# A two-block transformer on one core: one host-ordered weight array, six landing slots shared with the low halves, and a straight load list

## The chip, the cores and the metric

One core of one Trainium2 chip. The metric is the device time of one execution in microseconds, the median of three runs.

## The reference

Two blocks run one after the other on 256 tokens of width 1024, all in float32. Only the parts that stream weights matter here.

```python
# first block: for each of 2 layers
mix = diff_moba_mixer(x, hy_w_in, ...)   # layer 0: h = x @ w_in (1024x3072), attention, @ w_out (1024x1024)
mix = gla_mixer(x, gla_w_in, ...)        # layer 1: h = x @ w_in (1024x3088), gated linear attention, @ w_out
x = layer_norm(ALPHA * x + mix, ...)
x = layer_norm(ALPHA * x + square(relu(x @ ffn_w1)) @ ffn_w2, ...)      # 1024x4096, 4096x1024
# second block: for each of 2 layers
x = x + attention(rmsnorm(x), w_qkv, w_o)          # layer 0; layer 1 is a pooling mixer
x = x + memory_cross_attention(rmsnorm(x), rmsnorm(mem), w_q, w_kv, w_o)
u = conv3(rmsnorm(x) @ w_up)                       # 1024x5632
x = x + (silu(u[..., :2816]) * u[..., 2816:]) @ w_down
```

## The kernel before

The weights are cut into 205 slabs of 1 MB (128 partitions x 2048 float32), used once each, in a fixed order. SyncE loads a slab into one of two landing slots (`raw`); ScalarE copies it to `wh` in the fp32r type (the high half), VectorE (for four slabs GpSimd) writes the remainder raw - wh to `wl` (the low half), and TensorE multiplies each slab three times: high x high, low x high, high x low. `wh` and `wl` are rings of four slots, and a slot is free when `slab_used` has counted its last matmul; a landing slot is free when `wl_ready` has counted its low half. ScalarE and VectorE do the splits in program order between the softmax, rotary, norm and activation work of the stages, three slabs ahead of TensorE. The activations live in SBUF throughout.

Of the kernel before, what the change touches and what calls it, by code (L numbers as in the profile page):

```python
# [24 lines left out]
P = 128  # L25
D = 1024
# [15 lines left out]
RAWS = 2  # L42
LOOKAHEAD = 3
CH = 512
# [72 lines left out]
QKV_COLS = [D, 0, CH]  # L117
QK_HEADS = [(16, 4), (0, 8), (8, 8)]
# [19 lines left out]
def build(nc, d):  # L138
    st, S = plan()
    out = d["out"]  # L140
    with ExitStack() as ctx:
# [7 lines left out]
        raw = sb("raw", [P, RAWS, SLAB])  # L149
        wh = sb("wh", [P, RING, SLAB], F32R)  # L150
        wl = sb("wl", [P, RING, SLAB], F32R)
# [76 lines left out]
        def slab_a(buf, slot):  # L228
            return buf[:, slot, :].rearrange("p (k n) -> p k n", n=CH)

        def slab_b(buf, slot):
            return buf[:, slot, :].rearrange("p (k n) -> p k n", n=T)

        def slab_dn(buf, slot):
            return buf[:, slot, :].rearrange("p (k n) -> p k n", n=D)
# [6 lines left out]
        raw_loaded = [sem(f"raw_loaded{i}") for i in range(RAWS)]  # L242
# [128 lines left out]
        @block.sync  # L371
        def _(sp):
            def load(s, src, view, i=None, step=0):
                if s >= RAWS:
                    sp.wait_ge(wl_ready, at(i, step, s - RAWS + 1))
                sp.dma_start(view(raw, s % RAWS), src).then_inc(raw_loaded[s % RAWS], 16)

            def kview(w):
                return w.rearrange("(k p) n -> p k n", p=P)

            def load_a(s, w, n0, i=None, step=0):
                for half in range(2):
                    load(s + half, kview(w)[:, 4 * half:4 * half + 4, bass.ds(n0, CH)], slab_a, i, step)

            def load_b(s, w, n0, i=None, step=0):
                load(s, kview(w)[:, :, bass.ds(n0, T)], slab_b, i, step)

            def load_dn(s, w, k0, i=None, step=0):
                load(s, kview(w)[:, bass.ds(k0, 2), :], slab_dn, i, step)

            def ffn(s0, w1, w2):
                load_b(s0, w1, 0)
                with sp.Fori(0, (SQ_GROUPS - 2) // 2) as i:
                    for j in (1, 2):
                        load_b(s0 + 2 * j - 1, w1, i * (2 * T) + j * T, i, 4)
                        load_dn(s0 + 2 * j, w2, i * 4 + 2 * (j - 1), i, 4)
                g = SQ_GROUPS - 1
                load_b(s0 + 2 * g - 1, w1, g * T)
                load_dn(s0 + 2 * g, w2, 2 * (g - 1))
                load_dn(s0 + 2 * g + 1, w2, 2 * g)  # L400

            def conv(s0, w1, w2):
                def group(g, i=None):
                    load_b(s0 + 3 * g - 1, w1, at(i, 4 * T, g * T), i, 12)
                    load_b(s0 + 3 * g, w1, at(i, 4 * T, D_FF2 + g * T), i, 12)
                    load_dn(s0 + 3 * g + 1, w2, at(i, 8, 2 * (g - 1)), i, 12)
                load_b(s0, w1, 0)
                load_b(s0 + 1, w1, D_FF2)
                with sp.Fori(0, (CV_GROUPS - 1) // 4) as i:
                    for g in range(1, 5):  # L410
                        group(g, i)
                for g in range(1 + (CV_GROUPS - 1) // 4 * 4, CV_GROUPS):
                    group(g)
                load_dn(s0 + 3 * CV_GROUPS - 1, w2, 2 * (CV_GROUPS - 1))

            sp.dma_start(X[:, :, :], d["x"][0].rearrange("(t p) d -> p t d", p=P)).then_inc(x_loaded, 16)
            for c, n0 in enumerate((0, 512, 1536, 2048, 1024, 2560)):
                load_a(st["hy_in"].s0 + 2 * c, d["hy_w_in"], n0)
            for c in range(2):
                load_a(st["hy_out"].s0 + 2 * c, d["hy_w_out"], c * CH)  # L420
            ffn(st["ffn0"].s0, d["ffn_w1"][0], d["ffn_w2"][0])
            s0 = st["gla"].s0
            load_b(s0, d["gla_w_in"], GLA_COLS - T)
            for j in range(4):
                load_b(s0 + 1 + j, d["gla_w_in"], j * T)
            for c in range(4):
                load_a(s0 + 5 + 2 * c, d["gla_w_in"], D + c * CH)
            for c in range(2):
                load_a(st["gla_out"].s0 + 2 * c, d["gla_w_out"], c * CH)
            ffn(st["ffn1"].s0, d["ffn_w1"][1], d["ffn_w2"][1])  # L430
            for l in range(2):
                for j in range(4):
                    load_b(st[f"mem{l}"].s0 + j, d["xattn_w_kv"][l], j * T)
                for c in range(2):
                    load_a(st[f"mem{l}"].s0 + 4 + 2 * c, d["xattn_w_kv"][l], D + c * CH)
                if l == 0:
                    for c in range(3):
                        load_a(st["qkv"].s0 + 2 * c, d["attn_w_qkv"], QKV_COLS[c])
                    for c in range(2):
                        load_a(st["wo"].s0 + 2 * c, d["attn_w_o"], c * CH)  # L440
                for j in range(4):
                    load_b(st[f"xq{l}"].s0 + j, d["xattn_w_q"][l], j * T)
                for c in range(2):
                    load_a(st[f"xo{l}"].s0 + 2 * c, d["xattn_w_o"][l], c * CH)
                conv(st[f"conv{l}"].s0, d["ffn_w_up"][l], d["ffn_w_down"][l])
            for t in range(TT):
                sp.wait_ge(xn_ready, xn_count("final", t))
                sp.dma_start(out[0, t * P:(t + 1) * P, :], xn[:, t, :]).then_inc(out_done, 16)
            sp.wait_ge(out_done, 16 * TT)
# [3 lines left out]
        def _(pool):  # L453
# [23 lines left out]
            def split(s):  # L477

                pool.wait_ge(wh_ready, s + 1)
                pool.wait_ge(wl_ready, s)  # L480
                nc.gpsimd.tensor_tensor(wl[:, s % RING, :], raw[:, s % RAWS, :], wh[:, s % RING, :].bitcast(F32), ALU.subtract)\
                    .then_inc(wl_ready, 1)
# [98 lines left out]
        def _(act):  # L581
# [7 lines left out]
            def split(s, i=None, dstep=0):  # L589

                if s >= S:
                    return
                act.wait_ge(raw_loaded[s % RAWS], at(i, 16 * dstep // RAWS, 16 * (s // RAWS + 1)))
                if s >= RING:
                    act.wait_ge(slab_used, at(i, dstep, s - RING + 1))
                nc.scalar.activation(wh[:, s % RING, :], raw[:, s % RAWS, :], ACT.Copy).then_inc(wh_ready, 1)  # L596
# [9 lines left out]
            def copy_a(stage, k, dst, i=None, nstep=0, base=0):  # L606

                s = stage.s0 + k[1]
                act.wait_ge(bank_ready, at(i, nstep, stage.r0 + k[0] + 1))
                nc.scalar.activation(dst(0), ps[base + 2 * (k[0] % 2)][:, :], ACT.Copy).then_inc(bank_free, 1)  # L610
                act.wait_ge(slab_used, at(i, 2 * nstep, s + 2))
# [71 lines left out]
            def ffn(name, base):  # L683
# [4 lines left out]
                def group(g, i=None):  # L688

                    up = s0 + 2 * g - 1 if g else s0  # L690
                    act.wait_ge(slab_used, at(i, 4, up + 1))
                    nc.scalar.activation(r[:, g % 2, :], ps[g % 2][:, :], ACT.Relu).then_inc(bank_free, 1)
                    act.wait_ge(hid_sq, at(i, 2, base + g + 1))
# [4 lines left out]
                with act.Fori(0, (SQ_GROUPS - 2) // 2) as i:  # L698
                    for g in (1, 2):
                        split(s0 + 2 * g - 1 + LOOKAHEAD, i, 4)  # L700
                        split(s0 + 2 * g + LOOKAHEAD, i, 4)
                        group(g, i)
                g = SQ_GROUPS - 1
# [53 lines left out]
            with act.Fori(0, 2) as i:  # L757
                for c in range(2):
                    split(g.s0 + 2 * c + LOOKAHEAD, i, 4)
                    split(g.s0 + 2 * c + 1 + LOOKAHEAD, i, 4)  # L760
                    copy_a(g, (c, 2 * c), lambda t: nat[:, t, bass.ds(i * 1024 + c * CH, CH)], i, 2)
            for c in (4, 5):
# [177 lines left out]
        def _(dve):  # L940
# [10 lines left out]
            def split(s, i=None, dstep=0):  # L951
# [4 lines left out]
                nc.vector.tensor_tensor(wl[:, s % RING, :], raw[:, s % RAWS, :], wh[:, s % RING, :].bitcast(F32), ALU.subtract)\  # L956
# [187 lines left out]
            def ffn(name, base):  # L1144
# [4 lines left out]
                def group(g, i=None):  # L1149
                    dve.wait_ge(bank_free, at(i, 2, stage.f0 + 4 + g + 1))  # L1150
                    nc.vector.tensor_tensor(h[:, g % 2, :], r[:, g % 2, :], r[:, g % 2, :], ALU.mult).then_inc(hid_sq, 1)
                    dve.wait_ge(hid_hi, at(i, 2, base + g + 1))
# [5 lines left out]
                with dve.Fori(0, (SQ_GROUPS - 2) // 2) as i:  # L1158
                    for g in (1, 2):
                        split(s0 + 2 * g - 1 + LOOKAHEAD, i, 4)  # L1160
                        split(s0 + 2 * g + LOOKAHEAD, i, 4)
                        group(g, i)
                g = SQ_GROUPS - 1
# [348 lines left out]
        def _(pe):  # L1512
# [21 lines left out]
            def chunk_a(stage, c, j, i=None, cstep=0, free=None, base=0, between=None):  # L1534


                for half in range(2):
                    s = stage.s0 + j + half
                    slab(s, i, 2 * cstep)
                    wa, wb = slab_a(wh, s % RING), slab_a(wl, s % RING)  # L1540
                    for t in range(TT):
                        if half == 0:
                            pe.wait_ge(bank_free, at(i, 2 * cstep, (stage.f0 if free is None else free) + 2 * c + t + 1))
# [491 lines left out]
```

## Time and profile before

| | us |
|---|---|
| median of three runs | 1413.38 (1412.26 to 1413.78) |
| profiled execution, span | 1409.8 |
| TensorE busy with matmuls | 1355.4 (96%) |
| VectorE busy | 871.6 (62%) |
| ScalarE busy | 661.7 (47%) |
| GpSimd busy | 110.3 (8%) |
| DMA moved | 233.42 MB, mean 166 GB/s, in 149326 packets |

The span is that of one profiled execution; the runs are timed apart from it. Engines work side by side, so their busy times overlap. The weight queue alone carries 144640 packets and 217.07 MB.

### The profile page before, as it was taken

Reading aid. Unit: us, or ns where it says so; the run is one execution under the profiler, and the core shown is the slowest. Engines: PE = TensorE matmul, PEld = TensorE weight load, DVE = VectorE, ACT = ScalarE, POOL = GpSimd, SP = SyncE. Lnnn points to the kernel's source line nnn. Section 1 sums busy time; section 2 is a strip of 40 time slices with the busy share of each in tenths; the row PEclk is TensorE's granted clock in tenths of the full one; section 3 lists DMA queues with packets and bytes.
Section 4 is the critical chain, followed back from the end, with each engine's and each line's share of the span. In section 5 each row is a group of like instructions: output and inputs, shape, how many; then the busy total and the mean of one; then the engine's idle time right before and its main releaser. Section 6 shows DMA issues by size and latency. Waiting matters only on the chain.

```text
span 1409.8 us, 20784 instructions
## 1 busy us (share of the span) xinstructions
PE 1355.4 (96%) x8456; PEld 1195.9 (85%) x8456; DVE 871.6 (62%) x936; ACT 661.7 (47%) x777; POOL 110.3 (8%) x146
## 2 busy tenths in 40 slices
PE   8978999999999999999997999999999999999997
PEld 5866899997987899999884788899999998899996
DVE  3767755556577755555577554776666544676664
ACT  3454444444743444444553352655555442555552
POOL 2031100000131100000113000100000100000000
PEclk9999999999999999999998999999999999999999
DMA  7650655555452565553741052565556452366551
GB/s 236 202 210 30 210 196 191 179 184 174 155 170 95 197 206 188 197 181 120 230 173 60 31 194 90 174 206 188 188 197 211 165 163 77 120 211 208 179 179 60
DMA packets 149326, 233.42 MB, mean 166 GB/s; under 512 B 3992, under 2 KB 103568, under 8 KB 149264
## 3 DMA queue, kind: packets, MB, share of 16 engines
q1 hardware_dynamic: 144640, 217.07, 46.6%
q0 software_dynamic: 4336, 14.77, 3.1%
q8 instruction: 44, 0.72, 0.2%
q10 hardware_dynamic: 288, 0.72, 0.1%
q14 instruction: 18, 0.15, 0.0%
HBM read 231.49 MB, written 1.05 MB: 165 GB/s over the span
## 4 chain that ended last, share of the span: by engine, by line
PE 81%; DVE 8%; DMA 4%; ACT 4%; issue 2%; POOL 1%; POOLq 0%; SPq 0%; DVEq 0%; ACTq 0%
PE ps L1598 13%; PE ps L1603 13%; PE ps L1599 13%; PE ps L1617 7%; PE ps L1618 7%; PE ps L1619 7%; PE ps L1550 3%; DMA raw<-in_hy_w_in 3%; PE ps L1552 3%; PE ps L1551 3%; DVE wl L956 2%; PE ps L1577 2%; PE ps L1579 2%; PE ps L1578 2%; PE ps L1777 2%; ACT wh L596 2%
## 5 line engine op out<-in xcount | busy, mean ns | idle before, releaser
L956 DVE TENSOR_TENSOR wl<-raw,wh 128x2048 fp32r<-128x2048 f32 x201 | 461.0, 2296 | 290.9 <-ACT wh L596 290.7
L596 ACT ACTIVATE wh<-raw 128x2048 fp32r<-128x2048 f32 x205 | 392.1, 1915 | 270.6 <-PE ps L1603 90.0
L1598 PE MATMUL ps<-xh,wh 128*128 128x256 f32 x1544 | 380.0, 284 | 3.0 <-DVE xl L969 2.3
L1599 PE MATMUL ps<-xh,wl 128*128 128x256 f32 x1544 | 378.7, 283 | 0.0
L1598 PEld LDWEIGHTS ps<-xh,wh 128*128 128x128 f32 x1544 | 295.9, 192 | 6.5 <-issue 4.3
L1599 PEld LDWEIGHTS ps<-xh,wl 128*128 128x128 f32 x1544 | 296.1, 192 | 2.1 <-issue 0.2
L1603 PE MATMUL ps<-xl,wh 128*128 128x256 f32 x1544 | 216.7, 283 | 0.0
L1603 PEld LDWEIGHTS ps<-xl,wh 128*128 128x128 f32 x1544 | 199.2, 192 | 0.0
L1617 PE MATMUL ps<-wh,hh 128*128 128x512 f32 x432 | 168.8, 391 | 0.4 <-DVE hl L1153 0.4
L1618 PE MATMUL ps<-wl,hh 128*128 128x512 f32 x432 | 168.7, 390 | 0.0
L1619 PE MATMUL ps<-wh,hl 128*128 128x512 f32 x432 | 168.1, 389 | 0.0
L1550 PE MATMUL ps<-wh,xh 128*128 128x512 f32 x272 | 107.5, 395 | 5.3 <-DVE wl L956 2.8
L1552 PE MATMUL ps<-wh,xl 128*128 128x512 f32 x272 | 106.0, 390 | 0.0
L1551 PE MATMUL ps<-wl,xh 128*128 128x512 f32 x272 | 105.9, 390 | 0.0
L1619 PEld LDWEIGHTS ps<-wh,hl 128*128 128x128 f32 x432 | 81.1, 188 | 17.3
L1617 PEld LDWEIGHTS ps<-wh,hh 128*128 128x128 f32 x432 | 81.3, 188 | 16.2 <-issue 0.6
L1618 PEld LDWEIGHTS ps<-wl,hh 128*128 128x128 f32 x432 | 81.3, 188 | 14.9
L717 ACT ACTIVATE arena<-ps,cw 128x256 f32<-128x256 f32 x88 | 44.8, 560 | 98.4 <-PE ps L1603 98.4
L1177 DVE SCALAR_TENSOR_TENSOR arena<-ps,cw,arena 128x255 f32<-128x255 f32 x88 | 38.5, 478 | 71.9 <-ACT arena L717 71.9
L474 POOL TENSOR_SCALAR rstd<-var 128x1 f32<-128x1 f32 (+2 forms) x32 | 11.3, 354 | 877.9 <-ACT xn L626 404.0
L603 ACT ACTIVATE xh<-ps 128x512 fp32r<-128x512 f32 x64 | 34.1, 596 | 94.0 <-PE ps L1525 94.0
L969 DVE TENSOR_TENSOR xl<-ps,xh 128x512 fp32r<-128x512 f32 x64 | 40.7, 685 | 46.3 <-ACT xh L603 46.3
(212 smaller groups left out, 1499.3 us busy)
## 6 DMA issues: line engine op xcount, KB each, us to landing
raw<-in_ffn_w SPq DMA_DIRECT2D x64, 1024.0 KB, 5.2
raw<-in_ffn_w_up SPq DMA_DIRECT2D x44, 1024.0 KB, 5.1
raw<-in_ffn_w_down SPq DMA_DIRECT2D x22, 1024.0 KB, 5.0
raw<-in_xattn_w_kv SPq DMA_DIRECT2D x16, 1024.0 KB, 5.3
raw<-in_gla_w_in SPq DMA_DIRECT2D x13, 1024.0 KB, 5.3
raw<-in_hy_w_in SPq DMA_DIRECT2D x12, 1024.0 KB, 5.2
raw<-in_xattn_w_q SPq DMA_DIRECT2D x8, 1024.0 KB, 5.5
raw<-in_xattn_w_o SPq DMA_DIRECT2D x8, 1024.0 KB, 5.2
```

The source lines that it names most:

```text
L596: nc.scalar.activation(wh[:, s % RING, :], raw[:, s % RAWS, :], ACT.Copy).then_inc(wh_ready, 1)
L717: ins = nc.scalar.activation(dst[:, a, :], bank2(bank)[:, a, :], ACT.Identity, scale=cw[:, l, 1, bass.ds(f, 1)], bias=cw[:, l, 3, bass.ds( ...
L956: nc.vector.tensor_tensor(wl[:, s % RING, :], raw[:, s % RAWS, :], wh[:, s % RING, :].bitcast(F32), ALU.subtract)\
L1550: nc.tensor.matmul(o, xh[:, kt, ts], wa[:, k, :], start=(kt == 0), stop=False)
L1551: nc.tensor.matmul(o, xh[:, kt, ts], wb[:, k, :], start=False, stop=False)
L1552: ins = nc.tensor.matmul(o, xl[:, kt, ts], wa[:, k, :], start=False, stop=(kt == KT - 1))
L1598: nc.tensor.matmul(o, wa[:, kt, cs], xh[:, kt, :], start=(kt == 0), stop=False)
L1599: nc.tensor.matmul(o, wb[:, kt, cs], xh[:, kt, :], start=False, stop=False)
L1603: ins = nc.tensor.matmul(o, wa[:, kt, cs], xl[:, kt, :], start=False, stop=(kt == KT - 1))
L1617: nc.tensor.matmul(o, hh[:, par, k, ts], wa[:, k, cs], start=False, stop=False, skip_group_check=True)
L1618: nc.tensor.matmul(o, hh[:, par, k, ts], wb[:, k, cs], start=False, stop=False, skip_group_check=True)
L1619: ins = nc.tensor.matmul(o, hl[:, par, k, ts], wa[:, k, cs], start=False, stop=last and k == 1, skip_group_check=True)
```

## The change

The host now cuts all streamed weights into slabs in the order of their use and stacks them as one array `w_slabs` (205 x 128 x 2048), so that each partition's 8 KB of a slab lie in one piece; the kernel before cut them on the chip, out of 13 arrays, in pieces of 1 KB (256 columns), 2 KB (512) or 4 KB (1024). `raw` is now another name for the memory of `wl`: six slots in which a slab lands and over which its low half is then written. `wl` and `raw` together had six slots before as well. A load waits until TensorE has used the slab six before it, no longer for the split of the slab two before it. SyncE's list has no loops. Because slots now repeat every 12 slabs (the ring of four for `wh` and of six for `wl`), the loops of the squared-ReLU feed-forward stages on ScalarE, VectorE and TensorE have bodies of six groups instead of two, run twice, with two more groups written out; the loops over the first projection are written out in full on ScalarE and TensorE.

```diff
 RING = 4
-RAWS = 2
+LOWS = 6
 LOOKAHEAD = 3
+TURN = 12
...
-        raw = sb("raw", [P, RAWS, SLAB])
         wh = sb("wh", [P, RING, SLAB], F32R)
-        wl = sb("wl", [P, RING, SLAB], F32R)
+        wl = sb("wl", [P, LOWS, SLAB], F32R)
+        raw = nc.alloc_sbuf_tensor_at("raw", [P, LOWS, SLAB], F32, offset=nc.sbuf_base - 4 * LOWS * SLAB)
...
+        def pair(s, n):
+            return [v.rearrange("p (k n) -> p k n", n=n) for v in (wh[:, s % RING, :], wl[:, s % LOWS, :])]
...
         @block.sync
         def _(sp):
-            def load(s, src, view, i=None, step=0):
-                if s >= RAWS:
-                    sp.wait_ge(wl_ready, at(i, step, s - RAWS + 1))
-                sp.dma_start(view(raw, s % RAWS), src).then_inc(raw_loaded[s % RAWS], 16)
-            def kview(w):
-                return w.rearrange("(k p) n -> p k n", p=P)
-            def load_a(s, w, n0, i=None, step=0):
-                for half in range(2):
-                    load(s + half, kview(w)[:, 4 * half:4 * half + 4, bass.ds(n0, CH)], slab_a, i, step)
...
+            def load(s):
+                if s >= LOWS:
+                    sp.wait_ge(slab_used, s - LOWS + 1)
+                sp.dma_start(raw[:, s % LOWS, :], d["w_slabs"][s]).then_inc(raw_loaded[s % LOWS], 16)
             sp.dma_start(X[:, :, :], d["x"][0].rearrange("(t p) d -> p t d", p=P)).then_inc(x_loaded, 16)
+            for s in range(S):
+                load(s)
...
 # ScalarE, split
-                act.wait_ge(raw_loaded[s % RAWS], at(i, 16 * dstep // RAWS, 16 * (s // RAWS + 1)))
+                act.wait_ge(raw_loaded[s % LOWS], at(i, 16 * dstep // LOWS, 16 * (s // LOWS + 1)))
                 if s >= RING:
                     act.wait_ge(slab_used, at(i, dstep, s - RING + 1))
-                nc.scalar.activation(wh[:, s % RING, :], raw[:, s % RAWS, :], ACT.Copy).then_inc(wh_ready, 1)
+                nc.scalar.activation(wh[:, s % RING, :], raw[:, s % LOWS, :], ACT.Copy).then_inc(wh_ready, 1)
...
 # VectorE, split
-                nc.vector.tensor_tensor(wl[:, s % RING, :], raw[:, s % RAWS, :], wh[:, s % RING, :].bitcast(F32), ALU.subtract)\
+                nc.vector.tensor_tensor(wl[:, s % LOWS, :], raw[:, s % LOWS, :], wh[:, s % RING, :].bitcast(F32), ALU.subtract)\
                     .then_inc(wl_ready, 1)
...
 # TensorE, feed-forward stage (ScalarE and VectorE alike)
-                with pe.Fori(0, (SQ_GROUPS - 2) // 2) as i:
-                    for g in (1, 2):
+                n = (SQ_GROUPS - 2) // (TURN // 2)
+                with pe.Fori(0, n) as i:
+                    for g in range(1, 1 + TURN // 2):
                         up(g, i)
                         down(g - 1, i)
+                for g in range(1 + n * TURN // 2, SQ_GROUPS - 1):
+                    up(g)
+                    down(g - 1)
...
 # TensorE, first projection
-            with pe.Fori(0, 3) as i:
-                for c in range(2):
-                    chunk_a(st["hy_in"], c, 2 * c, i, 2)
+            for c in range(6):
+                chunk_a(st["hy_in"], c, 2 * c)
...
 # host
+def slabs(a):
+    def cols(w, n0):
+        return [w[:, n0:n0 + T].reshape(KT, P, T)]
+    def chunk(w, n0):
+        return [w[k:k + 4 * P, n0:n0 + CH].reshape(4, P, CH) for k in (0, 4 * P)]
+    def rows(w, g):
+        return [w[g * T:(g + 1) * T].reshape(2, P, D)]
...
+    return np.stack([w.transpose(1, 0, 2).reshape(P, SLAB) for w in out])
```

## Rows read from the trace of the kernel before

**Rows 1.** The page: busy times, the chain by engine, weight loads to landing.

```profile
PE 1355.4 (96%) x8456; PEld 1195.9 (85%) x8456; DVE 871.6 (62%) x936; ACT 661.7 (47%) x777; POOL 110.3 (8%) x146
...
PE 81%; DVE 8%; DMA 4%; ACT 4%; issue 2%; POOL 1%; POOLq 0%; SPq 0%; DVEq 0%; ACTq 0%
...
raw<-in_hy_w_in SPq DMA_DIRECT2D x12, 1024.0 KB, 5.2
```

**Rows 2.** TensorE's waits, whole span: in total us, times, longest us.

```profile
PE ps L1751 <- ACT arena L673: 11.0, 6, 6.9
PE ps L1751 <- DVE arena L1099: 8.8, 4, 6.4
...
PE ps L1550 <- DVE wl L956: 2.8, 4, 1.1
```

**Rows 3.** Timeline of ScalarE, 70 to 125 us: start, length, instruction, idle before.

```profile
91.26 1.91 ACT L596 ACTIVATE wh<-raw 128x2048 fp32r<-128x2048 f32 x1 [2.70 <-DMA raw<-in_hy_w_out]
93.08 0.35 ACT L673 ACTIVATE arena<-ps,nb 128x128 f32<-128x128 f32 x1
```

More of the change, by code:

```diff
@@ L117 @@
 QKV_COLS = [D, 0, CH]
+STREAMED = ["hy_w_in", "hy_w_out", "ffn_w1", "ffn_w2", "gla_w_in", "gla_w_out", "xattn_w_kv", "attn_w_qkv", "attn_w_o", "xattn_w_q",
+            "xattn_w_o", "ffn_w_up", "ffn_w_down"]
 QK_HEADS = [(16, 4), (0, 8), (8, 8)]
@@ L226, in bank4 @@
             return ps[b][:, :].rearrange("p (a t) -> p a t", t=P)
[L228 to L235, printed above, removed]
+        def pair(s, n):
+            return [v.rearrange("p (k n) -> p k n", n=n) for v in (wh[:, s % RING, :], wl[:, s % LOWS, :])]
         def two(v, s):
             return v.rearrange("p h (n a s) -> p (h n) a s", a=2, s=s)
-        raw_loaded = [sem(f"raw_loaded{i}") for i in range(RAWS)]
+        raw_loaded = [sem(f"raw_loaded{i}") for i in range(LOWS)]
         wh_ready = sem("wh_ready")
@@ L385, in load_b @@
[L385 to L414, printed above, removed]
@@ L416, in _ @@
-            sp.dma_start(X[:, :, :], d["x"][0].rearrange("(t p) d -> p t d", p=P)).then_inc(x_loaded, 16)
-            for c, n0 in enumerate((0, 512, 1536, 2048, 1024, 2560)):
-                load_a(st["hy_in"].s0 + 2 * c, d["hy_w_in"], n0)
-            for c in range(2):
[L420 to L445, printed above, removed]
+            def load(s):
+                if s >= LOWS:
+                    sp.wait_ge(slab_used, s - LOWS + 1)
+                sp.dma_start(raw[:, s % LOWS, :], d["w_slabs"][s]).then_inc(raw_loaded[s % LOWS], 16)
@@ L480, in split @@
                 pool.wait_ge(wl_ready, s)
-                nc.gpsimd.tensor_tensor(wl[:, s % RING, :], raw[:, s % RAWS, :], wh[:, s % RING, :].bitcast(F32), ALU.subtract)\
+                nc.gpsimd.tensor_tensor(wl[:, s % LOWS, :], raw[:, s % LOWS, :], wh[:, s % RING, :].bitcast(F32), ALU.subtract)\
                     .then_inc(wl_ready, 1)
@@ L604, in prep, with copy_a @@
                             .then_inc(xh_done, 1)
-            def copy_a(stage, k, dst, i=None, nstep=0, base=0):
+            def copy_a(stage, k, dst, base=0):
                 s = stage.s0 + k[1]
-                act.wait_ge(bank_ready, at(i, nstep, stage.r0 + k[0] + 1))
+                act.wait_ge(bank_ready, stage.r0 + k[0] + 1)
                 nc.scalar.activation(dst(0), ps[base + 2 * (k[0] % 2)][:, :], ACT.Copy).then_inc(bank_free, 1)
-                act.wait_ge(slab_used, at(i, 2 * nstep, s + 2))
+                act.wait_ge(slab_used, s + 2)
                 nc.scalar.activation(dst(1), ps[base + 2 * (k[0] % 2) + 1][:, :], ACT.Copy).then_inc(bank_free, 1)
@@ L690, in group @@
                     up = s0 + 2 * g - 1 if g else s0
-                    act.wait_ge(slab_used, at(i, 4, up + 1))
+                    act.wait_ge(slab_used, at(i, TURN, up + 1))
                     nc.scalar.activation(r[:, g % 2, :], ps[g % 2][:, :], ACT.Relu).then_inc(bank_free, 1)
-                    act.wait_ge(hid_sq, at(i, 2, base + g + 1))
+                    act.wait_ge(hid_sq, at(i, TURN // 2, base + g + 1))
                     nc.scalar.activation(hh[:, g % 2, :, :].rearrange("p k t -> p (k t)"), h[:, g % 2, :], ACT.Copy).then_inc(hid_hi, 1)
@@ L697, in ffn @@
                 group(0)
-                with act.Fori(0, (SQ_GROUPS - 2) // 2) as i:
-                    for g in (1, 2):
-                        split(s0 + 2 * g - 1 + LOOKAHEAD, i, 4)
-                        split(s0 + 2 * g + LOOKAHEAD, i, 4)
+                n = (SQ_GROUPS - 2) // (TURN // 2)
+                with act.Fori(0, n) as i:
+                    for g in range(1, 1 + TURN // 2):
+                        split(s0 + 2 * g - 1 + LOOKAHEAD, i, TURN)
+                        split(s0 + 2 * g + LOOKAHEAD, i, TURN)
                         group(g, i)
+                for g in range(1 + n * TURN // 2, SQ_GROUPS - 1):
+                    splits(stage, 2 * g - 1, 2 * g + 1)
+                    group(g)
                 g = SQ_GROUPS - 1
@@ L756, in _ @@
             nat = ar(A_NAT, TT, 3072)
[L757 to L762, printed above, removed]
+            for c in range(6):
                 splits(g, 2 * c, min(2 * c + 2, 11))
@@ L1149, in group @@
                 def group(g, i=None):
-                    dve.wait_ge(bank_free, at(i, 2, stage.f0 + 4 + g + 1))
+                    dve.wait_ge(bank_free, at(i, TURN // 2, stage.f0 + 4 + g + 1))
                     nc.vector.tensor_tensor(h[:, g % 2, :], r[:, g % 2, :], r[:, g % 2, :], ALU.mult).then_inc(hid_sq, 1)
-                    dve.wait_ge(hid_hi, at(i, 2, base + g + 1))
+                    dve.wait_ge(hid_hi, at(i, TURN // 2, base + g + 1))
                     nc.vector.tensor_tensor(hl[:, g % 2, :, :].rearrange("p k t -> p (k t)"), h[:, g % 2, :],
@@ L1157, in ffn @@
                 group(0)
[L1158 to L1161, printed above, removed]
+                n = (SQ_GROUPS - 2) // (TURN // 2)
+                with dve.Fori(0, n) as i:
+                    for g in range(1, 1 + TURN // 2):
+                        split(s0 + 2 * g - 1 + LOOKAHEAD, i, TURN)
+                        split(s0 + 2 * g + LOOKAHEAD, i, TURN)
                         group(g, i)
+                for g in range(1 + n * TURN // 2, SQ_GROUPS - 1):
+                    splits(stage, 2 * g - 1, 2 * g + 1)
+                    group(g)
                 g = SQ_GROUPS - 1
@@ L1532, in stay_warm, with chunk_a @@
                     nc.tensor.matmul(ps[bank][:, :], zero_bf[:, 0:P], zero_bf[:, :], start=True, stop=True)
-            def chunk_a(stage, c, j, i=None, cstep=0, free=None, base=0, between=None):
+            def chunk_a(stage, c, j, free=None, base=0, between=None):
                 for half in range(2):
                     s = stage.s0 + j + half
-                    slab(s, i, 2 * cstep)
-                    wa, wb = slab_a(wh, s % RING), slab_a(wl, s % RING)
+                    slab(s)
+                    wa, wb = pair(s, CH)
                     for t in range(TT):
                         if half == 0:
-                            pe.wait_ge(bank_free, at(i, 2 * cstep, (stage.f0 if free is None else free) + 2 * c + t + 1))
+                            pe.wait_ge(bank_free, (stage.f0 if free is None else free) + 2 * c + t + 1)
                         if free is None and c == 0:
@@ L1572, in project_out @@
                                 pe.wait_ge(bank_free, stage.f0 + 2 * t + half + 1)
-                            wa, wb = slab_a(wh, s % RING), slab_a(wl, s % RING)
+                            wa, wb = pair(s, CH)
                             o = ps[2 * c + t][:, :]
@@ L1588, in slab_up @@
                 slab(s, i, step)
-                wa, wb = slab_b(wh, s % RING), slab_b(wl, s % RING)
+                wa, wb = pair(s, T)
                 if stage:
@@ L1611, in down_part @@
             def down_part(s, par, t, c, last=False):
-                wa, wb = slab_dn(wh, s % RING), slab_dn(wl, s % RING)
+                wa, wb = pair(s, D)
                 o = ps[4 + 2 * c + t][:, :]
@@ L1637, in up @@
                     if g:
-                        pe.wait_ge(bank_free, at(i, 2, stage.f0 + g + 3))
-                    slab_up(s0 + 2 * g - 1 if g else s0, g % 2, i=i, step=4, stage=None if g else stage)
+                        pe.wait_ge(bank_free, at(i, TURN // 2, stage.f0 + g + 3))
+                    slab_up(s0 + 2 * g - 1 if g else s0, g % 2, i=i, step=TURN, stage=None if g else stage)
                 def down(g, i=None):
-                    pe.wait_ge(hid_lo, at(i, 2, base + g + 1))
-                    slab_down(s0 + 2 * g + 2, g % 2, i, 4)
+                    pe.wait_ge(hid_lo, at(i, TURN // 2, base + g + 1))
+                    slab_down(s0 + 2 * g + 2, g % 2, i, TURN)
                 open_down()
                 up(0)
-                with pe.Fori(0, (SQ_GROUPS - 2) // 2) as i:
-                    for g in (1, 2):
+                n = (SQ_GROUPS - 2) // (TURN // 2)
+                with pe.Fori(0, n) as i:
+                    for g in range(1, 1 + TURN // 2):
                         up(g, i)
                         down(g - 1, i)
+                for g in range(1 + n * TURN // 2, SQ_GROUPS - 1):
+                    up(g)
+                    down(g - 1)
                 up(SQ_GROUPS - 1)
@@ L1805, in _ @@
             stay_warm(14, 4)
-            with pe.Fori(0, 3) as i:
-                for c in range(2):
-                    chunk_a(st["hy_in"], c, 2 * c, i, 2)
+            for c in range(6):
+                chunk_a(st["hy_in"], c, 2 * c)
             pe.wait_ge(cw_loaded, 16 * 8)
@@ L2003, in constants, with ffn, conv @@
     return {"c_table": np.ascontiguousarray(table), "c_levels": np.ascontiguousarray(levels), "c_pool": pool.reshape(T, 4 * T)}
+def slabs(a):
[5 more added lines that the diff above has]
+        return [w[g * T:(g + 1) * T].reshape(2, P, D)]
+    def ffn(w1, w2):
+        out = cols(w1, 0)
+        for g in range(1, SQ_GROUPS):
+            out += cols(w1, g * T) + rows(w2, g - 1)
+        return out + rows(w2, SQ_GROUPS - 1)
+    def conv(w1, w2):
+        out = cols(w1, 0) + cols(w1, D_FF2)
+        for g in range(1, CV_GROUPS):
+            out += cols(w1, g * T) + cols(w1, D_FF2 + g * T) + rows(w2, g - 1)
+        return out + rows(w2, CV_GROUPS - 1)
+    out = []
+    for n0 in (0, 512, 1536, 2048, 1024, 2560):
+        out += chunk(a["hy_w_in"], n0)
+    for c in range(2):
+        out += chunk(a["hy_w_out"], c * CH)
+    out += ffn(a["ffn_w1"][0], a["ffn_w2"][0])
+    out += cols(a["gla_w_in"], GLA_COLS - T)
+    for j in range(4):
+        out += cols(a["gla_w_in"], j * T)
+    for c in range(4):
+        out += chunk(a["gla_w_in"], D + c * CH)
+    for c in range(2):
+        out += chunk(a["gla_w_out"], c * CH)
+    out += ffn(a["ffn_w1"][1], a["ffn_w2"][1])
+    for l in range(2):
+        for j in range(4):
+            out += cols(a["xattn_w_kv"][l], j * T)
+        for c in range(2):
+            out += chunk(a["xattn_w_kv"][l], D + c * CH)
+        if l == 0:
+            for c in range(3):
+                out += chunk(a["attn_w_qkv"], QKV_COLS[c])
+            for c in range(2):
+                out += chunk(a["attn_w_o"], c * CH)
+        for j in range(4):
+            out += cols(a["xattn_w_q"][l], j * T)
+        for c in range(2):
+            out += chunk(a["xattn_w_o"][l], c * CH)
+        out += conv(a["ffn_w_up"][l], a["ffn_w_down"][l])
+    return np.stack([w.transpose(1, 0, 2).reshape(P, SLAB) for w in out])
 def kernel(**inputs):
@@ L2026 @@
         arrays[f"ffn_norm{l}"] = a["ffn_norm_2"][l]
+    arrays["w_slabs"] = slabs(arrays)
+    for name in STREAMED:
+        del arrays[name]
     arrays.update(constants())
```

## The prediction

> TensorE bounds the kernel almost everywhere: it is busy for 1355.4 of 1409.8 us, and 81% of the chain that ended last is its own matmuls, against 4% for DMA [rows 1]. The diff leaves every matmul and every split (ScalarE's high half, VectorE's low half) as it is, so only TensorE's idle 54.4 us can shrink.
>
> What moves is when a slab is asked for. Before, the load of slab s waits until slab s-2 is split, and that split itself waits for slab s-6 to be used; after, the load waits for slab s-6 alone, so it is issued at least one split earlier everywhere, and the first six go out at once. In the two feed-forward stages and the convolution stages slabs were already in time: TensorE's whole wait for a low half is 2.8 us in four waits [rows 2], mostly at the start of the kernel. I expect all of it to go: 2.8 us.
>
> The second place is the first attention. ScalarE, in order, stands in front of a split for an output-projection slab for 2.70 us, because that slab is still landing, and the first exponentials start only behind it at 93.08 us [rows 3]. TensorE pays for that in its 6.4 us wait for a copied transpose [rows 2]. With the slab landed earlier the 2.70 us go; the split's own 1.91 us stay. The 11.0 us of waits for exponentials, mostly in the later attention, hang on VectorE's statistics, not on a transfer, and stay.
>
> Fewer and longer DMA packets may shorten a 5.2 us landing [rows 1], but outside these two places a landing is hidden. A few loop turns fewer are worth under 1 us of what idle time no wait explains. Sum: 1413.4 - 2.8 - 2.7 - 0.4 = 1407.5 us.
>
> The strongest way to the other side: six transfers in flight and the low half written in place disturb the matmuls' reads of SBUF; 1% on 1355.4 us is 13.6 us, which makes 1421 us.
>
> I predict 1407.5 us, range 1402 to 1411.5; chances 0.75 faster, 0.18 within 0.2%, 0.07 slower.

## The result and the profile after

The changed kernel takes 1407.65 us (median of five runs, 1406.28 to 1409.38) beside 1413.67 us for the kernel before (median of five, 1412.26 to 1413.95). The ratio is 0.996, 95% interval 0.9948 to 0.9973: 6.0 us, or 0.4%, less. The profiled executions span 1404.6 and 1409.8 us, 5.2 us apart; the other 0.8 us of the two medians is within the spread of the runs.

The page of the changed kernel (busy times, chain by engine, loads to landing) answers to [rows 1]. The split on VectorE and one matmul group stand between:

```profile
PE 1352.6 (96%) x8456; PEld 1196.1 (85%) x8456; DVE 870.1 (62%) x936; ACT 661.7 (47%) x777; POOL 115.3 (8%) x146
...
DMA packets 34775, 233.56 MB, mean 166 GB/s; under 512 B 3992, under 2 KB 4240, under 8 KB 8464
...
PE 88%; DVE 6%; ACT 3%; issue 2%; POOL 1%; DMA 1%; POOLq 0%; SPq 0%; DVEq 0%; ACTq 0%
...
L888 DVE TENSOR_TENSOR wl<-raw,wh 128x2048 fp32r<-128x2048 f32 x201 | 459.5, 2291 | 246.1 <-ACT wh L529 245.9
...
L1534 PE MATMUL ps<-xh,wh 128*128 128x256 f32 x1544 | 380.0, 284 | 3.0 <-DVE xl L901 2.3
...
raw<-in_w_slabs SPq DMA_DIRECT2D x205, 1024.0 KB, 4.9
```

DMA has fallen from 4% to 1% of the chain, and TensorE risen from 81% to 88%. A slab lands in 4.9 us in the median over the whole kernel, where the slabs of the first projection took 5.2. The matmul is as long as before (284 ns), and so is the split on VectorE (2291 ns; 2296 before), although it now writes over its own input while more transfers are in flight.

TensorE's waits in the changed kernel (in total us, times, longest us) answer to [rows 2]; the wait for a low half is gone from the list, and the waits for exponentials have grown from 11.0 to 12.2 us:

```profile
PE ps L1691 <- ACT arena L606: 12.2, 6, 8.0
PE ps L1691 <- DVE arena L1031: 7.3, 4, 5.0
...
PE ps L1486 <- DVE xl L901: 3.1, 2, 2.4
```

ScalarE's timeline of the changed kernel answers to [rows 3]:

```profile
85.14 1.90 ACT L529 ACTIVATE wh<-raw 128x2048 fp32r<-128x2048 f32 x1
91.68 0.37 ACT L606 ACTIVATE arena<-ps,nb 128x128 f32<-128x128 f32 x1 [4.63 <-DVE nb L1048]
```

The split no longer waits for its slab, as forecast, and it is over (87.04 us) before the first exponential starts. The exponentials now wait 4.63 us for something else, VectorE's statistics (the negated row maxima, `nb`).

Where the 5.2 us lie is read from the start times of the same instruction in both traces. Here is first TensorE's timeline of the kernel before: the first matmul, the transposes behind the first projection, the first transpose of the first attention's probabilities:

```profile
14.06 0.47 PE L1550 MATMUL ps<-wh,xh 128*128 128x512 f32 x1 [1.85 <-DVE xl L969]
...
82.73 0.69 PE L1814 MATMUL ps<-con,qk 44*128 44x44 f32 x8
...
98.27 0.48 PE L1751 MATMUL ps<-con,arena 128*128 128x128 f32 x1 [6.45 <-DVE arena L1099]
```

The same three in the changed kernel:

```profile
13.92 0.47 PE L1486 MATMUL ps<-wh,xh 128*128 128x512 f32 x1 [2.38 <-DVE xl L901]
...
79.42 0.69 PE L1753 MATMUL ps<-con,qk 44*128 44x44 f32 x8
...
93.51 0.47 PE L1691 MATMUL ps<-con,arena 128*128 128x128 f32 x1 [5.00 <-DVE arena L1031]
```

The lead is 0.14 us at the first matmul, 3.31 us behind the first projection and 4.76 us at the opening of the first attention. The other 1,300 us of the kernel add 0.4 us. The opening of the attention, from the transposes to the first transposed probabilities, takes 98.27 - 82.73 = 15.54 us before and 93.51 - 79.42 = 14.09 us after, 1.45 us less.

### The profile page after: what moved, and what is told of

Same layout as the page of the kernel before. It is cut to its first block, busy times and chain, and to the rows that moved or that the text cites. A ratio compares the mean times of both kernels' runs of the same rounds, so it can differ in the third digit from the quotient of the medians.

```text
span 1404.6 us, 20256 instructions
## 1 busy us (share of the span) xinstructions
PE 1352.6 (96%) x8456; PEld 1196.1 (85%) x8456; DVE 870.1 (62%) x936; ACT 661.7 (47%) x777; POOL 115.3 (8%) x146
## 2 busy tenths in 40 slices
DMA packets 34775, 233.56 MB, mean 166 GB/s; under 512 B 3992, under 2 KB 4240, under 8 KB 8464
## 4 chain that ended last, share of the span: by engine, by line
PE 88%; DVE 6%; ACT 3%; issue 2%; POOL 1%; DMA 1%; POOLq 0%; SPq 0%; DVEq 0%; ACTq 0%
PE ps L1534 13%; PE ps L1539 13%; PE ps L1535 13%; PE ps L1553 7%; PE ps L1554 7%; PE ps L1555 7%; PE ps L1486 4%; PE ps L1487 4%; PE ps L1488 4%; PE ps L1513 2%; PE ps L1515 2%; PE ps L1514 2%; PE ps L1717 2%; PE ps L1461 1%; PE ps L1691 1%
## 5 line engine op out<-in xcount | busy, mean ns | idle before, releaser
L888 DVE TENSOR_TENSOR wl<-raw,wh 128x2048 fp32r<-128x2048 f32 x201 | 459.5, 2291 | 246.1 <-ACT wh L529 245.9
```

What stands on the lines that cost most here:

```text
L888: nc.vector.tensor_tensor(wl[:, s % LOWS, :], raw[:, s % LOWS, :], wh[:, s % RING, :].bitcast(F32), ALU.subtract)\
```

## Why the first projection waited: the chain

The chain of the kernel before, start and length, in its first 50 us:

```profile
1.23 7.83 DMA raw<-in_hy_w_in
...
9.08 1.92 ACT wh L596
...
11.03 2.30 DVE wl L956
...
13.35 8.44 DMA raw<-in_hy_w_in
21.81 1.93 ACT wh L596
...
23.76 2.30 DVE wl L956
26.08 6.80 DMA raw<-in_hy_w_in
```

One landing slot's round is a load, ScalarE's copy and VectorE's remainder, and only then the next load. The two slots go round side by side, so a round brings two slabs: 8.44 + 1.93 + 2.30 = 12.7 us at first, then 6.80 + 1.93 + 2.30 = 11.0 us. TensorE uses two slabs in 48 matmuls, which start every 0.227 us: 10.9 us. So the loads paced it until the landings came down to 5.2 us. How long VectorE and ScalarE stood idle in front of an operation on a landed slab, over the whole span of the kernel before (us, times):

```profile
  DVE wl L956: 290.7, 136
  ACT wh L596: 138.7, 54
```

and of the changed kernel:

```profile
  DVE wl L888: 245.9, 118
  ACT wh L529: 14.2, 5
```

ScalarE's waits for a slab went from 138.7 to 14.2 us. These 124 us less bought 5.2 us, so few of the waits stood on the path.

## Experiments

All were timed in turn with the kernel before. The first four share one set of its runs (median 1412.53 us), the last two another (1411.36 us). The kernel before itself moves by 2.3 us between the three sets, so kernels of different sets are compared by their ratios; the changed kernel has 0.996.

### Late issue, everything else as changed

```diff
                 if s >= LOWS:
                     sp.wait_ge(slab_used, s - LOWS + 1)
+                if s >= 2:
+                    sp.wait_ge(wl_ready, s - 1)
```

> The changed kernel with one more wait on SyncE: a load also waits for the low half of the slab two before it, as in the kernel before. Layout, six slots, straight list and loop bodies stay as changed. Theory A (the earlier issue is the whole gain): the 6.0 us come back, 1412.5 to 1414 us, and TensorE waits for low halves in the first projection again. Theory B (the gain is the layout, 34775 packets for 149326): it stays within 1 us of 1407.7 us. Theory C (loop turns): also near 1407.7 us.

Measured: 1409.8 us, ratio 0.9979 (0.997 to 0.9988). None of the three theories hit: the kernel kept 2.7 us of the gain. The chain of this kernel says how:

```profile
13.66 7.43 DMA raw<-in_w_slabs
21.11 1.93 ACT wh L531
23.06 2.30 DVE wl L890
25.38 5.50 DMA raw<-in_w_slabs
30.90 1.92 ACT wh L531
32.84 2.30 DVE wl L890
```

The round is the old one again, but its landings are shorter, 7.43 and 5.50 us where the kernel before had 8.44 and 6.80. The first projection takes 80.69 - 14.38 = 66.31 us, 2.4 us less than before, about what the two landings gave up (2.3 us). While loads are asked for late, their length counts. The first attention opens at 95.29 us, between 98.27 and 93.51.

### Strided pieces, early issue

`pieces` lists, for each slab, its columns or rows in the 13 original arrays.

```diff
-                sp.dma_start(raw[:, s % LOWS, :], d["w_slabs"][s])
+                n, piece = pieces[s]
+                sp.dma_start(raw[:, s % LOWS, :].rearrange("p (k n) -> p k n", n=n), piece)
```

> The changed kernel with the 13 original weight arrays and their pieces of 1 to 4 KB, each load issued as early as in the changed kernel. Theory A: within 1 us of 1407.7 us, since 5.2 us landings are hidden once they are asked for early. Theory B: 1411 us or more.

Measured: 1408.02 us, ratio 0.9966 (0.9953 to 0.9979), as theory A (the early issue) said. The packets are back (149335) and cost nothing that can be told apart: the span is 1404.9 us beside 1404.6.

### Late issue from slab 12 on

```diff
+                if s >= 12 and s >= 2:
+                    sp.wait_ge(wl_ready, s - 1)
```

> The changed kernel, with the old wait put back for slab 12 and all behind it; only the 12 slabs of the first projection are asked for early. By the traces the first projection is worth 3.3 us of the 5.2 us of the two spans, the first attention 1.5 us and the second 0.5 us, so 1409.5 to 1410.5 us. If the early issue is worth more in the stages behind, about 1412 us or more; if it is worth nothing there, 1407.7 us.

Measured: 1407.79 us, ratio 0.9964 (0.9951 to 0.9977). Nothing was lost that can be told apart from the changed kernel (0.996), so I had the split between the stages wrong: an early first projection also lets the slab of the first attention land in time. That slab, number 14, is asked for at 70.86 us, where the kernel before asks at 81.76, and ScalarE's split in front of the exponentials starts at 85.34 us without a wait for DMA:

```profile
85.34 1.90 ACT L531 ACTIVATE wh<-raw 128x2048 fp32r<-128x2048 f32 x1
91.88 0.37 ACT L608 ACTIVATE arena<-ps,nb 128x128 f32<-128x128 f32 x1 [4.64 <-DVE nb L1050]
```

### The low half of slab 14 on VectorE, late in the attention

In the changed kernel GpSimd writes the low halves of slabs 13 and 14. Here VectorE writes that of slab 14, beside the attention.

```diff
-            for j in range(1, LOOKAHEAD):
-                split(st["hy_out"].s0 + j)
+            split(st["hy_out"].s0 + 1)
...
+                if k == 8:
+                    dve.wait_ge(wl_ready, st["hy_out"].s0 + 2)
+                    split(st["hy_out"].s0 + 2)
```

> The changed kernel, with the low half of slab 14 written by VectorE inside the first attention behind its ninth pair, and no longer by GpSimd at its start. In both traces one VectorE operation on SBUF that takes 0.17 or 0.35 us elsewhere takes 3.73 us at the start of the attention while GpSimd writes that low half for 4.50 us. If GpSimd's operation is what holds it, the statistics of the first pair take 0.17 us, the first exponential starts about 3.5 us earlier, VectorE pays 2.3 us later in its order, and the kernel ends at 1405.2 to 1407 us. If VectorE was slow for another reason, the long operation stays and the time is 1407.7 to 1410 us.

Measured: 1405.88 us, ratio 0.9949 (0.9936 to 0.9961). GpSimd's timeline in the changed kernel has the low half of slab 14:

```profile
87.12 4.50 POOL L414 TENSOR_TENSOR wl<-raw,wh 128x2048 fp32r<-128x2048 f32 x1 [11.40 <-ACT wh L529]
```

and VectorE's, beside it, a 128x2 operation of 3.73 us:

```profile
87.45 0.42 DVE L1043 TENSOR_REDUCE mx<-ps 128x2 f32<-128x256 f32 x1 [0.63 <-PE ps L1663]
87.91 3.73 DVE L1048 TENSOR_SCALAR nb<-mx 128x2 f32<-128x2 f32 x1
91.56 0.41 DVE L1043 TENSOR_REDUCE mx<-ps 128x2 f32<-128x256 f32 x1
92.00 0.17 DVE L1048 TENSOR_SCALAR nb<-mx 128x2 f32<-128x2 f32 x1
```

VectorE's timeline in the experiment has the same operation with no GpSimd work beside it:

```profile
89.12 0.42 DVE L1042 TENSOR_REDUCE mx<-ps 128x2 f32<-128x256 f32 x1 [0.63 <-PE ps L1665]
89.58 0.17 DVE L1047 TENSOR_SCALAR nb<-mx 128x2 f32<-128x2 f32 x1
```

From the transposes behind the projection to the first transposed probabilities it takes 81.08 to 91.61, 10.53 us, where the changed kernel takes 14.09. The 3.56 us less are 3.73 - 0.17, so GpSimd's operation held it. About 2 us of them reach the end of the kernel: the two kernels of this set that are as fast as the changed one took 1408.02 and 1407.79 us. (The projection itself ended 1.66 us later in this profiled execution, by a dip of TensorE's clock told of at the end.)

### Both taken back

```diff
+                if s >= 2:
+                    sp.wait_ge(wl_ready, s - 1)
                 n, piece = pieces[s]
```

> The changed kernel with both taken back: pieces of 1 to 4 KB from the 13 arrays, and each load waiting for the low half of the slab two before it. What is left of the change is the six slots, the straight list on SyncE and the longer loop bodies. The late issue alone left 1409.8 us beside 1412.5 us for the kernel before, and the strided pieces alone 1408.0 us. If the two remove the same wait, the late wait of a landing, this kernel is back at 1412 to 1413.5 us (ratio 0.9995 to 1.001), and the part that the late kernel kept, 2.7 us, is the shorter landing. If that part belongs to the loops or the straight list, it stays near 1409.8 us.

Measured: 1413.49 us, ratio 1.0011 (0.9999 to 1.0022). Nothing is left of the gain, so the six slots as such, the straight list and the longer loop bodies are worth nothing that shows. Eight of these eleven runs had a mean granted clock of 0.989 or 0.990, against six of the 23 of the kernel before; the two at 0.993 took 1410.42 and 1411.53 us, as the kernel before did at 0.993 and 0.994 (1410.61 to 1411.45).

### Both taken back, for the first 12 slabs alone

```diff
+                if 2 <= s < 12:
+                    sp.wait_ge(wl_ready, s - 1)
                 n, piece = pieces[s]
```

> The same, but only the loads of the first 12 slabs (the first projection) wait late; all behind are asked for early. If the first projection carries the gain, as the run with the late wait from slab 12 on says (1407.8 us, nothing lost), most of it is gone here: 1410 to 1412.5 us, with at most the 1.5 us at the opening of the first attention kept. If the stages behind carry it, the time is near that of the strided kernel with all loads early, 1408.0 us.

Measured: 1412.26 us, ratio 1.0001 (0.999 to 1.0011). The first projection carries most of the gain. This kernel goes from the transposes behind the projection (82.72) to the first transposed probabilities (96.81) in 14.09 us, just as the changed one, where the kernel before takes 15.54. Whether these 1.45 us reach the end of the kernel the ratio does not show: they lie at the edge of its interval. The trace is of one of the three fastest runs (1408.96 to 1409.01 us, all at a mean granted clock of 0.993), which lie about 2 us under the kernel before at 0.993 and 0.994; the other nine do not.

## Why the prediction was right, and where its terms were not

**The main cause.** Most of the gain comes from asking for the first projection's slabs early. In the kernel before, a landing slot was free only when its slab had been split, so load, high half and low half stood in one chain: at first 8.44 + 1.93 + 2.30 = 12.7 us for two slabs, which TensorE uses in 10.9 us. With six slots and a load that waits only for the slab six before, the first projection runs without a gap: 13.92 to 79.42 us is 65.50 us for 288 matmuls, 0.227 us each, where the kernel before took 68.67. The late issue, each load waiting for the split of the slab two before it, was put back in parts; the times are given as ratios to the kernel before, and the changed kernel has 0.996 (0.9948 to 0.9973). Late for all slabs, and with the pieces of 1 to 4 KB out of the 13 original arrays, the kernel was back at the time of the kernel before (1.0011, 0.9999 to 1.0022). Late for the first 12 slabs alone, with those pieces, it was too (1.0001, 0.999 to 1.0011). Late from slab 12 on, with the host's layout, it lost nothing that shows (0.9964, 0.9951 to 0.9977).

**The forecast, 1407.5 us against 1407.65 us measured,** was a sum of three terms: 2.8 us for TensorE's waits for low halves at the start, 2.7 us for a late slab at the first attention, 0.4 us for the rest. The traces give 3.3, 1.45 and 0.4 us, which sum to the 5.2 us of the spans. That the forecast came within 0.15 us is luck: the two main terms missed in opposite directions, the medians differ by 0.8 us more than the spans do, and the median of the kernel before moved between 1411.36 and 1413.67 us from one set of runs to another.

**First term, too small: 2.8 us forecast, 3.3 us measured.** The forecast took TensorE's listed waits for low halves over the whole kernel; of the 2.8 us only 2.3 lie in the first projection, in three gaps. But the records show matmuls 0.39 us long that start every 0.227 us, so every gap is drawn 0.16 us shorter than it is. From start to start the three gaps are 1.30, 1.52 and 0.60 us, 2.7 us more than three steps of 0.227, and behind each of them the second matmul comes 0.1 us late as well. The stage's length, 68.67 against 65.50 us, shows all of it: 3.17 us. The other 0.14 us are the earlier first matmul.

**Second term, mis-sized and partly mis-explained: 2.7 us forecast, 1.45 us measured.** ScalarE did stand in front of a split for 2.70 us, and that wait did go. But the forecast took the whole wait of an engine for a gain of the path. The first exponentials also need VectorE's statistics, which in the kernel before were ready at 91.23 + 0.17 = 91.40 us:

```profile
91.23 0.17 DVE L1116 TENSOR_SCALAR nb<-mx 128x2 f32<-128x2 f32 x1
```

The exponentials started at 93.08 us, so ScalarE's late split held them for 1.7 us at most. The forecast also kept the split's own 1.91 us on the path; in the changed kernel the split is over before the statistics are there, and it has left the path. Wait and split together, 4.61 us on ScalarE, were worth about 1.6 us.

What stayed is a second delay, which the forecast did not see. In the kernel before, VectorE's scaling of the first pair's probabilities takes 3.73 us instead of 0.35, while GpSimd writes the low half of a slab:

```profile
93.25 4.50 POOL L481 TENSOR_TENSOR wl<-raw,wh 128x2048 fp32r<-128x2048 f32 x1 [5.91 <-ACT wh L596]
```

```profile
94.10 3.73 DVE L1097 TENSOR_SCALAR arena<-arena,rr,lam 128x128 f32<-128x128 f32 x1
97.86 0.35 DVE L1099 SCALAR_TENSOR_TENSOR arena<-arena,rr 128x128 f32<-128x128 f32 x1
```

In the changed kernel GpSimd starts right behind ScalarE's earlier split (87.12 us) and meets the statistics, one step earlier in VectorE's order; a 128x2 operation that takes 0.17 us elsewhere takes 3.73. The block moved with the split and was kept: it cost 3.73 - 0.35 = 3.38 us before and 3.73 - 0.17 = 3.56 us after. The 1.6 us less these 0.2 us are the 1.45 us of the traces. With that low half given to VectorE late in the attention the operation took 0.17 us, the opening shrank from 14.09 to 10.53 us, and the kernel took 1405.9 us, ratio 0.9949 (0.9936 to 0.9961).

Two readings of the forecast beside this term were wrong. It called TensorE's 6.4 us wait one for a copied transpose; the row names the output of VectorE's last step on the first pair's probabilities. And it expected the 11.0 us of waits for exponentials to stay; they are 12.2 us in the changed kernel, the longest, in the second attention, 8.0 us instead of 6.9.

The Trainium skill, SBUF — State Buffer, section Who interferes with whom, says that VectorE and GpSimd share a port pair by an exclusive lock, which `tensor_scalar` can need and `tensor_reduce` cannot. The trace agrees: beside GpSimd's 4.50 us the `tensor_scalar` on the statistics took 3.73 us and ended with it (91.64 and 91.62 us), and the `tensor_reduce` ahead of it took 0.42 us, as elsewhere.

**The two terms were not independent.** The forecast gave the attention its own cause, a slab of the next stage landing late. In the kernel before, that slab (slab 14) was asked for at 81.76 us, and ScalarE could start on it at 91.26, 9.5 us later. Four loads of 512 KB that GpSimd had issued from 79.70 to 81.29 us were in flight beside it. The first of them, and then the slab's own load:

```profile
79.70 0.55 POOL L455 DMA_DIRECT2D gains<-in_ln_mix_g  x1 [60.21 <-DVE arena L1142]
```

```profile
81.76 0.37 SPq L376 DMA_DIRECT2D raw<-in_hy_w_out  x1
```

The changed kernel asks for it at 63.20 us. With the late issue kept from slab 12 on, it was asked for at 70.86 us, since the projection's splits ended earlier, and the attention took as long to open as in the changed kernel (14.10 us). The opening also gained when only the first 12 slabs were late (14.09 us again for 15.54), so either is enough.

**The layout was judged half right.** The forecast said that shorter landings are hidden outside the two places, and left them out of the sum. Inside them they count as long as the loads are late: with the late issue and the host's layout the kernel took 1409.8 us, 2.7 us under the kernel before, and landings of 7.43 and 5.50 us stood in its chain in place of 8.44 and 6.80. With the early issue and the 1 to 4 KB pieces it took 1408.0 us, 4.5 us under it. The two do not add: each removes the same wait, and the early issue removes nearly all of it alone. Four times fewer packets (34775 for 149326) were worth nothing that can be measured once the loads were early.

**Loop turns.** The forecast gave them the last 0.4 us. With both the late issue and the pieces of 1 to 4 KB back, and the long loop bodies kept, nothing of the gain was left (ratio 1.0011). What made the last 0.4 us in the traces was not isolated.

**What was ruled out.** The strongest case for slower was that six transfers in flight and a low half written in place disturb TensorE's reads, for 13.6 us. The 128x256 matmul takes 284 ns in both kernels, and VectorE's subtraction 2291 ns in place against 2296 before. The Trainium skill, SBUF — State Buffer, section SBUF: two separate sides, says that a DMA cannot be slowed by a compute operation nor the reverse; these two numbers agree.

## What to carry to other kernels

A landing slot that is freed by the processing of its data puts load and processing in one chain; compare that round (load + high half + low half, 12.7 us for two slabs) with what the consumer needs (10.9 us), and look first where landings are long: here at the start of the kernel (8.44 and 6.80 us) and behind another engine's loads (9.5 us), against a median of 5.2 us in the first projection. Where a stage is read for gaps, take its length over its number of matmuls and not the list of waits. When a wait is to be removed, ask what else the operation behind it needs, and when that is ready: here the exponentials had to stay for the statistics, and 1.6 us were to be had where the engine had waited 2.70. Then follow what moves along: a GpSimd operation that blocks VectorE travelled with the split, and taking it away was worth another 3.56 us at that place, about 2 us of them at the end of the kernel.

## What the runs showed of the hardware that was not expected

A VectorE operation on two values per partition can take 3.73 us: it did in the changed kernel beside GpSimd's 4.50 us subtraction. In the kernel before the 3.73 us fell on the 128x128 scaling, and the reciprocal just ahead of it, also beside GpSimd's subtraction, kept its 0.17 us. At the second attention the same happens in both kernels, where GpSimd writes two low halves one behind the other (9.14 and 9.13 us): VectorE's scaling on 128x16 values takes 4.46 us there, and its product of statistics on 128x2 values 3.79 and 3.78 us. That place was left as it was.

TensorE's clock goes with some of the scatter of 2 to 6 us between runs of one kernel: in the second set of its runs the kernel before took 1414.02 to 1416.35 us at a mean granted clock of 0.989, and 1410.61 to 1411.45 us at 0.993 and 0.994. In the kernel with the low half of slab 14 on VectorE, the granted clock was 0.72 of the 2.4 GHz level from 14 to 20 us, a share of that stretch at the 1.2 GHz level, and 19 matmuls started where the changed kernel started 27 at 1.00; in both TensorE had waited 2.4 us just before. With all loads early and the pieces of 1 to 4 KB it had waited 2.62 us and the clock stayed at 1.00; with the first 12 or all loads late and those pieces it had waited 2.62 us too, and the clock was 0.72 in both kernels, so the length of the wait alone does not tell the two apart. The windows of the changed kernel and then of that experiment (TensorE, its weight loads, VectorE, ScalarE, GpSimd busy; clock; DMA share; GB/s):

```profile
14.00:20.00 6.00, 6.00 (x27) 4.94 (x28) 6.00 (x6) 4.33 (x3) 5.21 (x11) 1.00 1.01 325
...
90.00:100.00 10.00, 6.42 (x29) 4.90 (x30) 7.57 (x23) 5.72 (x28) 1.62 (x1) 0.66 0.00 0
```

```profile
14.00:20.00 6.00, 6.00 (x19) 4.81 (x20) 6.00 (x6) 4.38 (x3) 5.23 (x11) 0.72 1.01 329
...
90.00:100.00 10.00, 7.53 (x43) 4.92 (x42) 7.66 (x28) 6.43 (x33) 0.00 (x0) 1.00 0.00 0
```

The second pair of lines is the first attention: behind a TensorE wait of 5.00 us the clock was 0.66, and with that wait cut to 1.44 us it stayed at 1.00. The dip at the start made the projection 1.6 us longer (67.09 against 65.50 us), so a difference of 1 or 2 us between two profiled spans can be the clock's alone. In the kernel before and the changed one the granted clock was 1.00 over the whole first projection, and the 3.17 us there are not of this kind.
